# Casting FFN weights over the first three passes, table steps one tile apart, mixer steps every seven blocks

## The chip, the cores and the metric

One program runs on all eight cores of one Trainium2 chip. Each pair of cores works on one of four sequences; each core owns half of its 4096 tokens for queries and outputs, and computes keys, values and the first feed-forward block for all 4096. There is no traffic between cores. The time is device microseconds of the slowest core.

## The reference, cut to what matters

```python
x = x + 0.5 * swiglu(rms_norm(x, ffn1_norm), w_gate, w_up, w_down)       # stage A
proj = rms_norm(x, mix_norm) @ w_in                                       # stage A
c_q_in, c_kv_in, k_r, u = split(proj)
y_mla = mla_mixer(...)       # causal attention, 4 heads                   # stage C
y_ssm = s5_mixer(u, ...)     # complex diagonal state-space scan            # tables in A, scan in C
x = x + concat(norm(y_mla), norm(y_ssm)) @ w_o                            # stage D
x = x + memory_cross_attention(...)                                       # stage D
x = x + 0.5 * swiglu(rms_norm(x, ffn2_norm), ...)                         # stage D
```

D_MODEL is 1024, D_FF 2752, the mixer has 32 groups of 16 channels with 64 complex states.

## The kernel before

**Stage A** (`a_pe`, `a_act`, `a_dve`, `a_pool`, `a_sp`) makes eight passes over 512 tokens each. A pass has 22 gate/up tiles f (`gu`: 8 matmuls for gate, 8 for up, each 128x512) and 8 down tiles d (22 matmuls each). All engines walk one hand-written list, `order_a`, in which the side work of earlier tokens hangs on the tiles: projections, key and query norms of pass p-1 (`post_sides`), and in passes 2 to 5 the tables of one quarter of the state-space mixer (`table_sides`, 64 channels of every group of 4 x 4, quarter c in pass c+2). Gate tile f waits for the product `act` of tile f-2; a sigmoid-gated product needs ScalarE's `sil` (line 377) and VectorE's multiply (line 389).

Weights of this feed-forward arrive as f32. In pass 0 GpSimd's queue (q0 in the profile) casts each tile into a ring of 6 (`wgu`, 512 KB in bf16) or 3 (`wd`, 704 KB) buffers, SyncE's queue (q1) stores each cast tile back to DRAM as bf16 (`wguB`, `wdB`), and passes 1 to 7 load those copies over q1. A buffer is free again when its matmuls are done and, in pass 0, its store has landed. The other projection weights (`w_in`, `w_ukv`, `w_uq`, 3.9 MB together as bf16) follow on q0 after the last `wd` tile; the memory's `wkv` (2.1 MB) stands near the front of the queue. The second feed-forward's weights are cast DRAM to DRAM in 30 pieces (`cast2`), six in each of passes 1 to 5.

The tables: `t_dt` (tile 7), `t_red` (8), coefficients (9 and 14), powers in blocks of four (10 to 13 and 15 to 18), rotation and FIR taps (19, 20). In each of these steps VectorE computes, and ScalarE's part (an exp or sin, or a copy to bf16, lines 768 to 796) stands in the same tile's place in the list: ScalarE waits there for VectorE's result, and only then goes to `sil` of the next tile, for which VectorE's next product waits. `load_tables` brings the quarter's constants (`mixc`) at tile 6; `store_tables` stores the results at tile 21, and VectorE's `ckvn` waits for the stores.

**Stage C** runs 160 attention blocks n (16, 32, 48 and 64 for the four query groups m) in PE's order: scores of n+1, values of n, then the mixer's items of `mixer_sides` for n. Per quarter c there are four `z` (input product), `scan`, `turn` (rotation), and eight `y` (output product). `z`, `y` and the attention's norm share PSUM bank 7. Quarter c begins at block CB[c] = 22, 52, 82, 112; its `z`, `scan`, `turn` are packed two blocks apart and its `y` follow at CB+9, +11, ... +23. SyncE's queue carries all loads and stores of stage C in program order (`c_sp`): `load_first` (inputs of `z`), `load_second` (17 transfers, inputs of `y`), and `store_y`, 64 transfers of 16 KB from the tile `yev`. VectorE writes `y` of quarter c into `yev` (line 1622) and waits before the first one for all 64 transfers of quarter c-1. `load_q(m+1)` is issued when the loop of `c_sp` is at the first block of group m.

**Stage D** (second feed-forward, cross attention) is not touched.

Of the kernel before, what the change touches and what calls it, by code (L numbers as in the profile page):

```python
# [41 lines left out]
CB = [22, 52, 82, 112]  # L42
# [83 lines left out]
def table_sides(c):  # L126

    out = {7: [("t_dt", c)], 8: [("t_red", c)], 9: [("t_coef", c, "i")], 10: [("t_pow", c, "i", 0)], 11: [("t_pow", c, "i", 1)],
           12: [("t_pow", c, "i", 2)], 13: [("t_pow", c, "i", 3)], 14: [("t_coef", c, "o")], 15: [("t_pow", c, "o", 0)],
           16: [("t_pow", c, "o", 1)], 17: [("t_pow", c, "o", 2)], 18: [("t_pow", c, "o", 3)], 19: [("t_fir", c), ("t_rot", c)], 20: [("t_strip", c)]}  # L130
    return out


def mixer_sides():

    out = {}
    for c in range(4):
        for q4 in range(4):
            out.setdefault(CB[c] + 2 * q4, []).append(("z", c, q4))
            out.setdefault(CB[c] + 2 * q4 + 1, []).append(("scan", c, q4))  # L140
            out.setdefault(CB[c] + 2 * q4 + 2, []).append(("turn", c, q4))
        for g in range(8):
            out.setdefault(CB[c] + 9 + 2 * g, []).append(("y", c, g))
    return out


def order_a():
    out = [("sq1", 0, k) for k in range(8)] + [("n1sum", 0), ("h", 0)]
    piece = 0
    for c in range(8):  # L150
# [8 lines left out]
        for f in range(NF):  # L159
# [84 lines left out]
def emit(nc, known, stack):  # L244
# [155 lines left out]
    def load_wgu(e, w, sc, i):  # L400
# [4 lines left out]
        if i >= NS:  # L405
            w.wait_ge(*w.at("up", 8 * sc + (i - NS) // NF, (i - NS) % NF))
            if sc == 0 and i - NS < NF:
                w.wait_ge(*w.at("wgu_st", i - NS))
# [4 lines left out]
    def load_wd(e, w, sc, i):  # L413
        p, d = 8 * sc + i // 8, i % 8
        s = i % 3
        if i >= 3:
            w.wait_ge(*w.at("down", 8 * sc + (i - 3) // 8, (i - 3) % 8))
            if sc == 0 and i - 3 < 8:
                w.wait_ge(*w.at("wd_st", i - 3))
# [110 lines left out]
    def a_pe(e, w):  # L530
        hs = F["hs"]
        for it in order_a():
# [85 lines left out]
            elif kind == "t_fir":  # L618
                b = bank_pe(w, it)
                w.wait_ge(*w.at("bm", c))  # L620
                w.wait_ge(*w.at("ca", c, 4))
# [37 lines left out]
    def a_act(e, w):  # L659
        hs = F["hs"]  # L660
        for it in order_a():
# [76 lines left out]
            elif kind == "kn":  # L738
                h = it[2]
                w.wait_ge(*w.at(*it, "p"))  # L740
                if c:
                    w.wait_ge(*w.at("ksum", c - 1, h, "ss"))
                e.activation(out=knsq[:, h, :], in_=bank(it), func=AF.Square).then_inc(*ACs.up("knsq", c, h))
# [8 lines left out]
            elif kind == "q":  # L752
# [1374 lines left out]
```

## Time and profile before

| | |
|---|---|
| median of 3 runs | 2742.78 us (2734.0 to 2864.98) |
| the profiled execution | 2740.41 us, its span on core 7 2738.9 us |
| the eight cores' spans | 2716.4 to 2738.9 us, mean granted clock 0.905 to 0.913 |
| busy | PE 2223.0 us (81%), VectorE 1076.7 (39%), ScalarE 894.0 (33%), GpSimd 202.0 (7%) |
| stage A | 0 to 1501 us; pass 0 begins its matmuls at 30.1, pass 1 at 221.3, pass 7 at 1279.7 |
| stage C | attention from 1520.8 to 1950 us |
| stage D | 1950 us to the end |

The page gives 40 slices of the span; in the first three the DMA engines are 90% busy and more. The chain that ended last passes through matmuls for about half of the span. Rows further down are of core 7, the slowest; the stretches are passes 0, 1, 3 and 6, from first gate matmul to first gate matmul, and stage C from block 16 to its last block; a row of the timeline gives start, length, engine, line, operation, and in brackets how long the engine had been idle and what released it.

### The profile page before, as it was taken

The numbers are of one execution on the slowest core, as the hardware profiler recorded it, in microseconds if no ns is written. First come the engines' busy times: TensorE is split into PE (matmuls) and PEld (weight loads), VectorE is DVE, ScalarE is ACT, GpSimd is POOL, SyncE is SP. The second block draws the span as 40 slices with busy tenths as digits, with TensorE's granted clock in tenths as the row PEclk, the third lists the DMA queues.
The fourth block names the chain that finished last, engine by engine and source line by source line (L and its number), as shares of the span: only waits on it lengthen the run. The fifth ranks groups of instructions, "written<-read, shape, count | busy, mean of one in ns | idle before, by whom it ended". The sixth has DMA issues, their size and how long they took to land.

```text
span 2738.9 us, 30162 instructions; the slowest of 8 cores (2716.4 to 2738.9 us)
## 1 busy us (share of the span) xinstructions
PE 2223.0 (81%) x10004; PEld 914.6 (33%) x10004; DVE 1076.7 (39%) x2198; ACT 894.0 (33%) x1490; POOL 202.0 (7%) x296
## 2 busy tenths in 40 slices
PE   5767998797897987999995377888355998999997
PEld 2323433343342332444432122222021443444443
DVE  2112245546446355424234265543143344343421
ACT  2312343332332423334234243443333233332310
POOL 1100000000000000000000353320000000000000
PEclk9978999999999998999996679898677999999999
DMA  9989655464564655545321833321532335363352
GB/s 205 217 199 227 159 160 160 124 192 111 149 188 104 175 155 141 164 147 154 102 92 39 262 84 72 84 61 17 94 123 77 96 110 175 107 189 97 108 166 84
DMA packets 158919, 367.68 MB, mean 134 GB/s; under 512 B 62896, under 2 KB 78896, under 8 KB 156464
## 3 DMA queue, kind: packets, MB, share of 16 engines
q1 hardware_dynamic: 137520, 282.12, 35.3%
q0 software_dynamic: 21248, 83.64, 14.5%
q8 instruction: 83, 1.36, 0.2%
q14 instruction: 68, 0.56, 0.1%
HBM read 343.03 MB, written 84.53 MB: 156 GB/s over the span
## 4 chain that ended last, share of the span: by engine, by line
PE 49%; DVE 16%; DMA 13%; ACT 8%; SPq 6%; issue 6%; POOL 1%; DVEq 0%; ACTq 0%; POOLq 0%
PE ps L366 12%; PE ps L347 10%; PE ps L353 8%; SPq L1304 3%; DMA wguB<-wgu 3%; DMA wgu<-i_ffn_wgu 3%; PE ps L1752 2%; DMA wdB<-wd 2%; PE ps L1419 2%; PE ps L1395 2%; DVE hs L920 1%; DVE act L389 1%; DMA mixc<-i_mixc 1%; SPq L1329 1%; ACT sil L377 1%
## 5 line engine op out<-in xcount | busy, mean ns | idle before, releaser
L347 PE MATMUL ps<-hbf,wgu 128*128 128x512 bf16 x1408 | 360.6, 402 | 109.6 <-DVE act L389 80.1
L366 PE MATMUL ps<-act,wd 128*128 128x512 bf16 (+1 forms) x1408 | 330.2, 387 | 24.1 <-DMA wd<-i_ffn_wd 24.1
L353 PE MATMUL ps<-hbf,wgu 128*128 128x512 bf16 x1344 | 326.3, 387 | 0.0
L389 DVE TENSOR_TENSOR act<-ps,sil 128x512 bf16<-128x512 f32 (+1 forms) x176 | 121.5, 690 | 412.0 <-PE ps L353 227.1
L347 PEld LDWEIGHTS ps<-hbf,wgu 128*128 128x128 bf16 x1408 | 139.6, 102 | 300.5 <-issue 175.7
L1511 ACT ACTIVATE PT<-ps 128x1024 bf16<-128x1024 f32 (+3 forms) x160 | 142.9, 894 | 265.0 <-PE ps L1398 264.8
L366 PEld LDWEIGHTS ps<-act,wd 128*128 128x128 bf16 (+1 forms) x1408 | 138.1, 99 | 215.1 <-issue 70.6
L353 PEld LDWEIGHTS ps<-hbf,wgu 128*128 128x128 bf16 x1344 | 134.4, 100 | 168.8 <-issue 24.7
L347 PE MATMUL ps<-hbf_d,wgu_d 128*128 128x512 bf16 x704 | 172.1, 389 | 14.8 <-DVE hbf_d L1919 14.8
L377 ACT ACTIVATE sil<-ps 128x512 f32<-128x512 f32 (+1 forms) x176 | 104.2, 592 | 187.5 <-PE ps L347 182.8
L366 PE MATMUL ps<-act_d,wd_d 128*128 128x512 bf16 x704 | 160.1, 380 | 0.0
L353 PE MATMUL ps<-hbf_d,wgu_d 128*128 128x512 bf16 x672 | 159.5, 380 | 0.0
L389 DVE TENSOR_TENSOR act_d<-ps,sil_d 128x512 bf16<-128x512 f32 x88 | 60.8, 697 | 205.8 <-PE ps L353 160.8
L673 ACT ACTIVATE hs<-xs 128x512 bf16<-128x512 f32 x64 | 40.3, 629 | 297.8 <-DVE xs L394 297.8
L1395 PE MATMUL ps<-Qa,Ka 128*128 128x512 bf16 (+3 forms) x320 | 96.5, 387 | 49.0 <-DMA Va<-VD 27.2
L1419 PE MATMUL ps<-PT,Va 128*128 128x512 bf16 (+3 forms) x320 | 94.7, 380 | 45.6 <-DVE PT L1567 20.2
L394 DVE SCALAR_TENSOR_TENSOR xs<-ps,xs 128x512 f32<-128x512 f32 x64 | 44.2, 691 | 184.1 <-PE ps L366 183.7
L347 PEld LDWEIGHTS ps<-hbf_d,wgu_d 128*128 128x128 bf16 x704 | 70.3, 100 | 103.3 <-issue 26.4
L366 PEld LDWEIGHTS ps<-act_d,wd_d 128*128 128x128 bf16 x704 | 67.6, 98 | 93.3 <-issue 17.6
L353 PEld LDWEIGHTS ps<-hbf_d,wgu_d 128*128 128x128 bf16 x672 | 66.0, 98 | 80.3 <-issue 2.3
L1837 ACT ACTIVATE hs_d<-xs_d 128x512 bf16<-128x512 f32 x64 | 40.3, 630 | 160.5 <-DVE xs_d L1907 160.5
L1752 PE MATMUL ps<-ycat,w_o 128*128 128x512 bf16 x256 | 67.3, 416 | 26.9 <-DVE ycat L1896 26.9
(307 smaller groups left out, 2654.1 us busy)
## 6 DMA issues: line engine op xcount, KB each, us to landing
wgu<-wguB SPq DMA_DIRECT2D x147, 512.0 KB, 4.2
wgu_d<-wguB SPq DMA_DIRECT2D x84, 512.0 KB, 3.6
wd<-wdB SPq DMA_DIRECT2D x56, 704.0 KB, 4.7
wd_d<-wdB SPq DMA_DIRECT2D x32, 704.0 KB, 4.2
xs<-i_xT SPq DMA_DIRECT2D x8, 2048.0 KB, 12.3
wgu<-i_ffn_wgu POOLq DMA_DIRECT2D x21, 512.0 KB, 18.3
wguB<-wgu SPq DMA_DIRECT2D x21, 512.0 KB, 16.6
wguB<-i_ffn_wgu POOLq DMA_DIRECT2D x21, 512.0 KB, 7.3
```

What stands on the lines that cost most here:

```text
L347: i = e.matmul(pg, lhsT=wt[:, k, 0:128], rhs=F["hbf"][:, k, :], start=k == 0, stop=k == 7)
L353: i = e.matmul(pu, lhsT=wt[:, k, 128:256], rhs=F["hbf"][:, k, :], start=k == 0, stop=k == 7)
L366: i = e.matmul(P[d % 4], lhsT=F["wd"][0:fs, s, f, :], rhs=F["act"][0:fs, f, :], start=f == 0, stop=f == NF - 1)
L377: e.activation(out=F["sil"][0:fs, f % 2, :], in_=P[2 * f % 4][0:fs, :], func=AF.Silu).then_inc(*ACs.up("sil", p, f))
L389: e.tensor_tensor(out=F["act"][0:fs, f, :], in0=up, in1=F["sil"][0:fs, f % 2, :], op=ALU.mult).then_inc(*DVs.up("act", p, f))
L394: e.scalar_tensor_tensor(out=x[:, d, :], in0=P[d % 4], scalar=0.5, in1=x[:, d, :], op0=ALU.mult, op1=ALU.add).then_inc(*DVs.up("res", p, d))
L673: e.activation(out=hs[:, d, :], in_=F["xs"][c % 2][:, d, :], func=AF.Square).then_inc(*ACs.up("sqx", c, d))
L1304: e.dma_start(out=yD[c, :, :, m, t, k, :].rearrange("g h j -> h g j"), in_=yev[16 * k:16 * k + 16, :, t, 32 * m:32 * m + 32]).then_inc(*dm ...
L1395: e.matmul(P[b + z][:, c0:512], lhsT=Ka[:, kb // 4, 2 * hp + z, ks], rhs=Qa[:, m % 2, 2 * hp + z, c0:512], start=True, stop=False)
L1419: e.matmul(P[4 + z][:, c0:512], lhsT=Va[:, kb, h * 128:(h + 1) * 128], rhs=PT[:, s, z, c0:512], start=i == 0, stop=i == ln - 1)
L1511: e.activation(out=PT[:, n % 4, :, c0:512], in_=PS[:, b:b + 2, c0:512], func=AF.Exp, scale=SCALE).then_inc(*ACs.up("exp", n))
L1752: i = e.matmul(b, lhsT=w_o[:, k, d * 128:(d + 1) * 128], rhs=ycat[:, k, :], start=k == 0, stop=k == 7)
```

## The change

1. **Weights.** Tiles are loaded from f32 with a cast in passes 0 and 1, and the odd tiles in pass 2 too. Nothing is stored in pass 0; even tiles are stored in pass 1, odd ones in pass 2. GpSimd's list now issues each cast load right after the gate/up or down tile whose buffer it takes. `w_in`, `w_ukv`, `w_uq` are issued at tile 19 of pass 0, ahead of pass 0's `wd` tiles 3 to 7. `cast2` runs in passes 3 to 7.
2. **Tables.** ScalarE's part of each step becomes an item of its own (`a_dt`, `a_lam`, `a_pow`, `a_rot`) one tile after VectorE's; steps are cut smaller and begin at tile 3; `mixc` is loaded at tile 1. The waits that protect shared buffers move from `ckvn` to `kn`, `kno`, `q` and `qo`.
3. **Mixer.** CB is 20, 49, 78, 107; quarter index q4 has its `z`, `scan`, `turn` and two `y` at +0, +2, +4, +6, +8 of CB+7*q4. `load_first` moves to CB[c-1]+22, `load_second` and `store_y` of the quarter before to CB[c]+1, and `load_q(1)` to the second of the key and value chunks. `turns` of a quarter wait turn by turn.

```diff
-CB = [22, 52, 82, 112]
+CB = [20, 49, 78, 107]
@@ table_sides
-    out = {7: [("t_dt", c)], 8: [("t_red", c)], 9: [("t_coef", c, "i")], 10: [("t_pow", c, "i", 0)], 11: [("t_pow", c, "i", 1)],
-           12: [("t_pow", c, "i", 2)], 13: [("t_pow", c, "i", 3)], 14: [("t_coef", c, "o")], 15: [("t_pow", c, "o", 0)],
-           16: [("t_pow", c, "o", 1)], 17: [("t_pow", c, "o", 2)], 18: [("t_pow", c, "o", 3)], 19: [("t_fir", c), ("t_rot", c)], 20: [("t_strip", c)]}
+    out = {3: [("a_dt", c)], 4: [("t_red", c, "i")], 5: [("t_red", c, "o"), ("a_lam", c, "i")],
+           6: [("t_coef", c, "i", 0), ("a_lam", c, "o")], 7: [("t_coef", c, "i", 1)], 8: [("t_coef", c, "i", 2)]}
+    for i, (s, b) in enumerate([("i", -1), ("i", 0), ("i", 1), ("i", 2), ("i", 3)]):
+        out.setdefault(9 + i, []).append(("t_pow", c, s, b))
+        if b >= 0:
+            out.setdefault(10 + i, []).append(("a_pow", c, s, b))
+    out.setdefault(14, []).extend([("t_coef", c, "o", 0), ("t_coef", c, "o", 1)])
+    out.setdefault(15, []).extend([("t_coef", c, "o", 2), ("t_pow", c, "o", -1)])
+    for b in range(4):
+        out.setdefault(16 + b, []).append(("t_pow", c, "o", b))
+        out.setdefault(17 + b, []).append(("a_pow", c, "o", b))
+    out.setdefault(20, []).append(("t_rot", c))
+    out.setdefault(21, []).extend([("a_rot", c), ("t_fir", c), ("t_strip", c)])
@@ mixer_sides
-            out.setdefault(CB[c] + 2 * q4, []).append(("z", c, q4))
-            out.setdefault(CB[c] + 2 * q4 + 1, []).append(("scan", c, q4))
-            out.setdefault(CB[c] + 2 * q4 + 2, []).append(("turn", c, q4))
-        for g in range(8):
-            out.setdefault(CB[c] + 9 + 2 * g, []).append(("y", c, g))
+            b = CB[c] + 7 * q4
+            for d, it in ((0, ("z", c, q4)), (2, ("scan", c, q4)), (4, ("turn", c, q4)), (6, ("y", c, 2 * q4)), (8, ("y", c, 2 * q4 + 1))):
+                out.setdefault(b + d, []).append(it)
+def from_f32(p, i):
+    return p < 2 or p == 2 and i % 2 == 1
+def stored_in(i):
+    return 1 + i % 2
@@ a_sp
-                if p == 0:
+                if p == stored_in(f):
...
-                if i + NS >= NF and i + NS < 8 * NF:
+                if i + NS < 8 * NF and not from_f32((i + NS) // NF, (i + NS) % NF):
                     load_wgu(e, w, 0, i + NS)
...
-                if f == 6 and 2 <= p < 6:
+                if f == 1 and 2 <= p < 6:
                     load_tables(e, w, p - 2)
@@ a_pool
             if kind == "gu":
+                i = c * NF + it[2] + NS
+                if i < 8 * NF and from_f32(i // NF, i % NF):
+                    load_wgu(e, w, 0, i)
+                if c == 0 and it[2] == 8:
+                    for d in range(3):
+                        load_wd(e, w, 0, d)
+                if c == 0 and it[2] == 19:
...
+                    e.dma_start(out=w_in[:, :, :], in_=W["w_in"].rearrange("p (k f) -> p k f", k=8)).then_inc(*dma["win_in"].up("w_in"))
...
@@ c_sp
             if c == 1:
                 load_un(e, w, 0)
+                load_q(e, w, 1)
...
-            if i == 0 and hp == 0 and m < 3:
+            if i == 0 and hp == 0 and 1 <= m < 3:
                 load_q(e, w, m + 1)
...
-                if c and n == CB[c - 1] + 9:
+                if c and n == CB[c - 1] + 22:
                     load_first(e, w, c)
-                if c and n == CB[c] - 4:
+                if c and n == CB[c] + 1:
                     load_second(e, w, c)
                     store_y(e, w, c - 1)
```

## Rows read from the trace of the kernel before

**Rows 1.** The page, part 4: the chain that ended last, by line

```profile
PE ps L366 12%; PE ps L347 10%; PE ps L353 8%; SPq L1304 3%; DMA wguB<-wgu 3%; DMA wgu<-i_ffn_wgu 3%; PE ps L1752 2%; DMA wdB<-wd 2%; PE ps L1419 2%; PE ps L1395 2%; DVE hs L920 1%; DVE act L389 1%; DMA mixc<-i_mixc 1%; SPq L1329 1%; ACT sil L377 1%
```

**Rows 2.** Stretches: length, busy PE, PEld, DVE, ACT, POOL; clock, DMA share, GB/s

```profile
30.10:221.30 191.20, 139.73 (x588) 58.66 (x588) 30.55 (x49) 48.02 (x75) 14.27 (x27) 0.87 0.96 206
221.30:388.40 167.10, 147.16 (x674) 65.73 (x674) 52.57 (x86) 51.02 (x91) 5.89 (x10) 0.94 0.69 179
...
570.20:754.50 184.30, 155.40 (x688) 66.89 (x687) 94.61 (x263) 62.76 (x125) 7.67 (x13) 0.94 0.54 150
...
1125.80:1279.70 153.90, 147.49 (x680) 66.19 (x679) 56.62 (x96) 54.09 (x98) 4.42 (x7) 0.98 0.51 152
...
1578.90:1941.60 362.70, 302.53 (x1520) 89.20 (x1520) 178.96 (x362) 157.13 (x190) 95.89 (x125) 0.89 0.29 60
```

**Rows 3.** DMA queues in pass 0 (30 to 221 us): packets, MB, share

```profile
q0 software_dynamic: 4140, 17.77, 62.6%
q1 hardware_dynamic: 5166, 21.52, 32.9%
```

**Rows 4.** The same view of pass 2 (388 to 570 us), q0

```profile
q0 software_dynamic: 1776, 6.42, 13.9%
```

**Rows 5.** The chain in order of time, pass 1: start, length, what

```profile
253.77 7.80 DMA posi<-i_pos
```

**Rows 6.** Timeline of VectorE in pass 3, tiles 14 to 20

```profile
660.04 0.16 DVE L842 TENSOR_TENSOR t_aro<-t_deco,t_rco 128x4 f32<-128x4 f32 x1
...
666.94 0.63 DVE L389 TENSOR_TENSOR act<-ps,sil 128x512 bf16<-128x512 f32 x1
...
670.20 0.29 DVE L878 TENSOR_TENSOR V<-V,AP 128x128 f32<-128x128 f32 x1
...
678.63 0.69 DVE L389 TENSOR_TENSOR act<-ps,sil 128x512 bf16<-128x512 f32 x1 [1.92 <-ACT sil L377]
679.43 0.43 DVE L878 TENSOR_TENSOR V<-V,AP 128x256 f32<-128x256 f32 x1
...
683.65 0.69 DVE L389 TENSOR_TENSOR act<-ps,sil 128x512 bf16<-128x512 f32 x1 [1.92 <-ACT sil L377]
...
689.54 0.69 DVE L389 TENSOR_TENSOR act<-ps,sil 128x512 bf16<-128x512 f32 x1 [1.60 <-ACT sil L377]
...
694.70 0.23 DVE L827 TENSOR_SCALAR V<-V 128x128 f32<-128x128 f32 x1
```

**Rows 7.** Timeline of ScalarE in pass 3, tiles 7 and 17

```profile
618.05 1.28 ACT L768 ACT_TABLE_LOAD   x1 [3.33 <-DMA mixc<-i_mixc]
619.35 0.26 ACT L768 ACTIVATE t_dti<-mixc 128x64 f32<-128x64 f32 x1
...
681.82 0.72 ACT L790 ACTIVATE CAb<-V 128x256 bf16<-128x256 f32 x2 [3.29 <-DVE V L884]
```

**Rows 8.** Timeline of PE in pass 6, tile 20 to the first down tile

```profile
1218.58 1.89 PE L347 MATMUL ps<-hbf,wgu 128*128 128x512 bf16 x8
...
1222.03 1.89 PE L347 MATMUL ps<-hbf,wgu 128*128 128x512 bf16 x8
...
1227.05 3.19 PE L366 MATMUL ps<-act,wd 128*128 128x512 bf16 x14
```

**Rows 9.** Timeline of PE in stage C, block 16

```profile
1578.94 1.01 PE L1395 MATMUL ps<-Qa,Ka 128*128 128x512 bf16 x2 [21.84 <-DMA QRa<-QrD]
```

**Rows 10.** Timeline of SyncE's queue in stage C, blocks 48 to 64

```profile
1669.05 7.53 SPq L1329 DMA_DIRECT2D TZ<-stripD  x16
...
1677.15 31.07 SPq L1304 DMA_DIRECT2D yD<-yev  x64
```

**Rows 11.** Line 1304, the stores of yev: issue times, who waited, landing

```profile
L1304 SPq DMA_DIRECT2D yD<-yev x256: 303/428/1727, 1677.2 to 1934.0; - x128
...
  DVE yev L1622: 23.3, 3
...
DMA to landing us min/median/max: 1.6/1.7/3.5
```

More of the change, by code:

```diff
@@ L406, in load_wgu @@
             w.wait_ge(*w.at("up", 8 * sc + (i - NS) // NF, (i - NS) % NF))
-            if sc == 0 and i - NS < NF:
-                w.wait_ge(*w.at("wgu_st", i - NS))
+            if sc == 0 and (i - NS) // NF == stored_in((i - NS) % NF):
+                w.wait_ge(*w.at("wgu_st", (i - NS) % NF))
+        if sc == 0 and from_f32(p, f):
+            e.dma_start(out=F["wgu"][:, s, 0:n], in_=wgu_d[0][:, c0:c0 + n]).then_inc(*dma["wgu_cast%d" % s].up("wgu", p, f))
+            return
         if sc == 0:
@@ L417, in load_wd @@
             w.wait_ge(*w.at("down", 8 * sc + (i - 3) // 8, (i - 3) % 8))
[L418 to L419 removed]
+            if sc == 0 and (i - 3) // 8 == stored_in((i - 3) % 8):
+                w.wait_ge(*w.at("wd_st", (i - 3) % 8))
+        if sc == 0 and from_f32(p, d):
+            e.dma_start(out=F["wd"][:, s, :, :], in_=wd_d[0][:, d, :].rearrange("p (f c) -> p f c", c=128)
+                        ).then_inc(*dma["wd_cast%d" % s].up("wd", p, d))
+            return
         if sc == 0:
@@ L1001, in a_dve @@
                     w.wait_ge(*w.at("st_q", c - 1))
+                if 1 <= c < 5:
+                    for k in ends_t(c - 1):
+                        w.wait_ge(*w.at(*k))
                 w.wait_ge(*DVs.last())
@@ L1123, in a_sp @@
                 i = p * 8 + d
-                if p == 0:
-                    w.wait_ge(*w.at("wd", 0, d))
-                    e.dma_start(out=wdB[0][:, d, :].rearrange("p (f c) -> p f c", c=128), in_=F["wd"][:, d % 3, :, :]
-                                ).then_inc(*dma["wd_out%d" % (d % 3)].up("wd_st", d))
-                if i + 3 >= 8 and i + 3 < 64:
+                if p == stored_in(d):
+                    w.wait_ge(*w.at("wd", p, d))
+                    e.dma_start(out=wdB[0][:, d, :].rearrange("p (f c) -> p f c", c=128), in_=F["wd"][:, i % 3, :, :]
+                                ).then_inc(*dma["wd_out%d" % (i % 3)].up("wd_st", d))
+                if i + 3 < 64 and not from_f32((i + 3) // 8, (i + 3) % 8):
                     load_wd(e, w, 0, i + 3)
@@ L1191, in a_pool @@
             c = it[1] if len(it) > 1 else None
-            if kind == "st_own":
+            if kind == "gu":
+                i = c * NF + it[2] + NS
[5 more added lines that the diff above has]
+                if c == 0 and it[2] == 19:
+                    for k in ends_m:
+                        w.wait_ge(*w.at(*k))
+                    e.dma_start(out=w_in[:, :, :], in_=W["w_in"].rearrange("p (k f) -> p k f", k=8)).then_inc(*dma["win_in"].up("w_in"))
+                    e.dma_start(out=w_ukv[:, :, :], in_=W["w_ukv"].rearrange("p (k f) -> p k f", k=2)).then_inc(*dma["wukv_in"].up("w_ukv"))
+                    e.dma_start(out=w_uq[:, :, :], in_=W["w_uq"].rearrange("p (k f) -> p k f", k=3)).then_inc(*dma["wuq_in"].up("w_uq"))
+            elif kind == "down":
+                i = c * 8 + it[2] + 3
+                if i < 64 and from_f32(i // 8, i % 8):
+                    load_wd(e, w, 0, i)
+            elif kind == "st_own":
                 w.wait_ge(*w.at("res", c, 7))
```

195 lines of the change are left out of this document (93 added, 102 removed).

## The prediction, made before the run

> **What bounds the kernel now.** I read the page first. Its chain of waits [rows 1] is spread: matmuls of the feed-forward, then transfers of its weights (`wguB<-wgu`, `wgu<-i_ffn_wgu`, `wdB<-wd`), the y stores (line 1304) and the constants `mixc`. No engine is full throughout, so each edit has to be priced in its own stage. I therefore cut the span at the first gate matmul of each pass [rows 2].
>
> The reader should see four different limits there. Pass 0 takes 191.2 us with DMA at 0.96: it waits for transfers. Pass 1 takes 167.1. Passes 2 to 5, which carry tables, run from 388.4 to 1125.8: 737.4 us, 184.4 each, with DMA and VectorE at about half. Pass 6 has the same feed-forward and projections and no tables: 153.9 us, PE busy for 147.5 of them. It is the yardstick. In stage C from block 16 on, PE is busy for 302.5 of 362.7 us, at a clock of 0.89.
>
> **Part 1, the weights.** Removed from pass 0: 17 MB of stores. The price of a cast: in pass 0 q0, nearly all casts, took 62.6% of 191.2 us for 17.77 MB of output, 6.7 us per MB with all 16 engines; q1 took 32.9% for 21.52 MB, 2.9 us per MB [rows 2, 3]. In pass 2, with less company, q0 moved 6.42 MB in 13.9% of 182 us, 25.3 us [rows 4]; 3.15 MB of it are six `cast2` tiles, the other 3.3 MB plain stores, 9.6 us at 2.9, which leaves 5.0 us per MB for a cast. So 5.0 to 6.7, by how crowded the engines are. Pass 0 afterwards is casts with little beside them; I take 5.8, in the middle.
>
> Until the last `wd` tile of pass 0 has landed, q0 now carries `wkv` 2.1 MB, 22 gate/up tiles 11.3, eight down tiles 5.8, the projection weights 3.9 (now ahead of down tiles 3 to 7) and the first six tiles of pass 1, 3.1: 26.2 MB, 152 us. q1 adds x twice, the memory and three stores, 7.2 MB, 21 us. With 4 us of start and 5 for the last down tile, pass 1 begins near 182 us instead of 221.3: **-39**. At 5.0 it would be 161, but there PE takes over (30.1 plus its 139.7 us of work is 170); at 6.7, 206. Bounds -51 and -15.
>
> The Trainium skill (DMA: Bandwidth & Descriptors, section Bandwidth) puts the HBM limit of one NeuronCore at about 358 GB/s. A cast reads four bytes for the two counted here, so by that page 1 MB costs about 5.6 us, an estimate, and pass 1 would begin about 5 us earlier than I say; the two rows lie on either side of it.
>
> Pass 1 loses a wait: the position load was issued only at 253.77, 32 us into the pass, and the chain goes through it [rows 5], because SyncE, in order, had first to wait for the stores of the last `wd` tiles. Afterwards SyncE has nothing to wait for in pass 0. PE alone would need pass 6's 153.9. DMA in pass 1: 16 MB of casts, 94 us; 7 MB of stores, 3 MB of bf16 loads for pass 2, x and the other results 5.4, 15.4 MB, 45 us: 139 of 154 us. Hidden by the ring of six, but with little room: 158, **-9**. Bounds: 154 and 182, if tiles run short as in the first rival. Pass 2 gets 6 MB of casts and 8 MB of stores in place of loads, about 110 us of 160: nothing. `cast2` in passes 6 and 7 lifts their DMA from 0.51 to about 0.6: **+2**. On GpSimd's queue the stores of K, V and Q stand between casts, but no cast is due within six tiles of them.
>
> **Part 2, the tables.** A table pass costs 30.5 us more than pass 6. VectorE is busy for 38 us more [rows 2], which its idle time would hold. But between two products it waits 1.92 us for `sil` [rows 6], and ScalarE had waited 3.29 us for VectorE's powers before it could go on to `sil` [rows 7]. They take turns: 683.65 - 678.63 = 5.02 us per tile, where PE needs 1222.03 - 1218.58 = 3.45 [rows 6, 8]. The change breaks the circle: the copy of block b stands a tile later, behind `sil`.
>
> VectorE's own work becomes the limit from tile 13 on [rows 6]. Product and gap 0.8 (678.63 to 679.43), hand-over 0.1, powers 683.65 - 1.92 - 679.43 = 2.3: tiles 13, 16, 17, 18 take 3.2 each, 12.8. Tiles 14 and 15 hold the whole output coefficient step, 666.94 - 660.04 = 6.9, the first powers, from 0.7 after 666.94 to 670.20, 2.5, and two products, 1.8: 11.2. Tile 19 has the 16th power on top: its step ended at 689.54 - 1.60 = 687.94, begun 0.8 after the product of 683.65: 3.5, with the product 4.4. Tile 20, the rotation, ran from 690.34 to 694.93; less 0.6 of waiting for ScalarE inside, 4.0, with the product 4.9. Sum 33.3 us.
>
> Behind it come two sines 0.7, a square 0.6 and the sum of squares on PE 1.9 before the first down tile: 36.5 us from the end of up 13. In pass 6 this stretch is 6 x 3.45 + (1227.05 - 1218.58) = 29.2 [rows 8]. VectorE costs 7.3 more, and PE's restart about 1.6, for after a wait its matmuls run at half clock (1.01 us for two in [rows 9]). With 1 us at the front a table pass takes 164, four take 656: **-81**. Bounds: 154, no loss, -121; 175, if half of the turn-taking stays, -37.
>
> At the front ScalarE gets two further pairs of table loads of 1.28 us [rows 7]. Its steps at tiles 3, 5 and 6 come to 2.9, 3.4 and 3.3 us, in tiles that carry projections beside their 3.45; `sil` slips by up to 3 us, which the two-tile slack of gate f takes up. `mixc`, late by 3.33 us at tile 7, is issued five tiles earlier and needed four tiles earlier, with a DMA no busier.
>
> The Trainium skill (ScalarE: Activation LUTs, section What ACT_TABLE_LOAD costs) says that each switch of set costs about 1.28 us and a drain of 1.38 more. The trace agrees on the load; its next activation starts 1.30 us after the load did, so no drain shows behind it. By the page ScalarE would spend 8 us more at the front of each pass, and my +1 would be about +4.
>
> **Part 3, the mixer.** Gain: block 16 waited 21.84 us for the queries of group 1 [rows 9], which stood behind `load_second` in SyncE's order. They now go out after the second K/V chunk: **-22**. The first `z` moves to block 20; its inputs stood ahead of those queries before, so it may wait a few microseconds at worst.
>
> Loss: `store_y`. Its 64 transfers occupy SyncE for 31.07 us, and the `load_second` ahead of it for 8.0 [rows 10]; the last takes 1.7 to land [rows 11]. VectorE's first `y` of quarter c waits for all 64 of quarter c-1. Before, the last `y` and this one lay 16 blocks apart (CB+23 to CB+39), and still VectorE waited 23.3 us in three times [rows 11]. Now the last `y` is at CB[c] and the next first one at CB[c]+6. SyncE may start only after the last `y`: 1.0 + 8.0 + 31.1 + 1.7 = 41.8 us until `yev` is free. Until VectorE gets there, seven blocks pass, at 302.5 / 144 = 2.1 us of PE's work each [rows 2] less some that ran at half clock: 14 us. VectorE stands for 28 us, and behind it bank 7 (so PE's next `z`, one block later) and the masks. Three times 28 is 84, with 3 each at half clock: **+93**. Off come the old waits, 23.3 and about 10 of half clock: **-33**. PE's idle time here is 60.2 us [rows 2]; of what these waits leave I give 13 to the packed `z`, `scan`, `turn`, which are now spread, less 5 for the `z` that follows the last `y` at once on bank 7: **-8** (bounds 0 and -25). Stage C: -22 + 93 - 33 - 8 = **+30**.
>
> **Sum.** -39 - 9 + 2 - 81 + 30 = -97. Against the profiled execution, 2740.4 us (span 2738.9 and 1.5 around it), 2643. The median before, 2742.8, is 2.4 above that execution; I leave the forecast at 2643.
>
> **Rivals.**
> - *Crowded casts.* At 6.7 us per MB pass 1 begins at 206 (24 more), and in pass 1 the DMA sum is 107 + 45 = 152, so tiles run short in its fast second half: 180 (22 more). 2689. For it: that was the price in pass 0. Against: the stores that crowded it are gone from there. 0.15.
> - *Table passes stay at 175,* because ScalarE's front slips through or some step still waits on the other engine: +44, 2687. Against: no wait in VectorE's new order asks for anything of the same tile. 0.12.
> - *The y stores do not bite,* as they would if they landed in time: stage C at -63, 2550. The old waits at 16 blocks' distance speak against it. 0.05.
> - *Slower.* If SyncE issued a y store in 1.0 us instead of 0.43 (line 1304 shows single ones of 1.73), `store_y` would take 65 us, 34 more at each of three quarters, 102 in all: 2745. That is the point from which it decides. But the 64 took 31.07 beside all the traffic of stage C: 0.04.
> - *Forecast,* 2605 to 2675: 0.64.
>
> **Numbers.** The range takes in the forecast and both cases near 2688: 2595 to 2695, 0.8 with their own spread. A measurement of this kernel tells about 2% from no change, 55 us, so the border is 2688. Faster: the forecast, the third rival, half of the first two, 0.64 + 0.05 + 0.13 = 0.82. Within 2%: 0.14. Slower: 0.04.
>
> **What would show it.** Pass 1's first gate near 182 us, DMA above 0.9 before it. Passes 2 to 5 at 164, VectorE without gaps from tile 13 to 20, ScalarE not waiting for powers. Block 16 without a DMA wait. Three idle stretches of PE of 27 us, at blocks 56, 85 and 114, with VectorE waiting for `yD<-yev` 28 us each. The forecast is wrong if these are missing, or if q0 needs clearly more or less than 5.8 us per MB in pass 0.

## The result: 2637.4 us, 3.6% less, and where it went

The changed kernel took 2637.4 us (median of 4 runs, 2634.5 to 2639.7), the kernel before beside it 2734.0 us (3 runs, 2730.1 to 2742.8). In some runs of any kernel the cores of one die or of both show a lower granted clock and the time is some per cent longer; such runs, here one of 2865.0 us of the kernel before, are left out of all times below. The ratio is 0.964, 95% interval 0.9609 to 0.9671: faster. Predicted were 2643, range 2595 to 2695.

In the profiled execution core 7 is again the slowest: span 2634.9 us, before 2738.9. Cut at the same points as in the prediction, the 104.0 us between them are these. The last column is the difference of the same stretch on the mean of the eight cores, each cut at its own matmuls:

| stretch, core 7 | before | after | difference | predicted | mean of 8 cores |
|---|---|---|---|---|---|
| start of pass 1 | 221.3 | 198.5 | -22.8 | -39 | -22.8 |
| pass 1 | 167.1 | 151.3 | -15.8 | -9 | -19.5 |
| passes 2 to 5, the tables | 737.4 | 648.8 | -88.6 | -81 | -86.8 |
| pass 6 | 153.9 | 152.7 | -1.2 | +2, with pass 7 | -0.7 |
| pass 7 to the first score of stage C | 241.1 | 235.9 | -5.2 | | -3.5 |
| stage C, blocks 0 to 16 | 58.1 | 39.8 | -18.3 | -22 | -18.3 |
| stage C, blocks 16 to 159 | 357.1 | 408.0 | +50.9 | +52 | +49.4 |
| the rest | 802.8 | 799.9 | -2.9 | 0 | -0.7 |

The rows of the same stretches after, as in [rows 2] (length, busy PE, PEld, DVE, ACT, POOL; clock, DMA share, GB/s): pass 0, 1, 2, 4, 6, and stage C from block 16 to 159:

```profile
30.00:198.50 168.50, 132.13 (x588) 58.26 (x588) 30.45 (x49) 48.06 (x75) 18.52 (x35) 0.87 0.98 165
198.50:349.80 151.30, 144.66 (x675) 65.34 (x675) 52.39 (x86) 51.50 (x91) 16.52 (x30) 0.99 0.90 190
349.80:511.60 161.80, 147.91 (x688) 66.15 (x686) 93.94 (x263) 68.82 (x129) 10.21 (x18) 0.97 0.74 204
673.80:835.60 161.80, 148.01 (x688) 66.22 (x687) 94.10 (x263) 68.82 (x129) 7.67 (x13) 0.97 0.59 171
998.60:1151.30 152.70, 145.45 (x680) 65.69 (x679) 56.59 (x96) 54.15 (x98) 7.50 (x13) 0.99 0.59 170
1427.00:1835.00 408.00, 298.26 (x1511) 88.72 (x1509) 184.63 (x360) 153.41 (x185) 113.76 (x147) 0.84 0.28 61
```

A table pass is 22 us shorter, although VectorE has the same work as before and ScalarE 6 us more (68.8 for 62.8, most of it four further table loads): PE waits less, and its granted clock rises from 0.94 to 0.97. It is still 9.1 us longer than pass 6. Pass 1 is even shorter than pass 6, at a DMA share of 0.90. In stage C PE is busy for as long as before, in 51 us more.

VectorE's chain in a table pass, pass 3: its products of tiles 13 and 21, and ScalarE's copy of the powers:

```profile
583.04 0.69 DVE L407 TENSOR_TENSOR act<-ps,sil 128x512 bf16<-128x512 f32 x1
616.33 0.69 DVE L407 TENSOR_TENSOR act<-ps,sil 64x512 bf16<-64x512 f32 x1
606.85 0.72 ACT L822 ACTIVATE CAb<-V 128x256 bf16<-128x256 f32 x2 [0.94 <-DVE V L920]
```

From product 13 to product 21 it is 33.3 us, the sum of the prediction to the tenth. ScalarE still waits for powers, 0.9 us in place of 3.3, but none of these products waits for `sil`.

The weights' chain has moved with them. The page's chain by line, as in [rows 1], and the queues from 0 to 198.5 us:

```profile
PE ps L384 13%; PE ps L365 12%; PE ps L371 11%; SPq L1340 3%; PE ps L1788 2%; PE ps L1455 2%; PE ps L1431 2%; PE ps L592 2%; DMA wd<-i_ffn_wd 2%; DVE hs L956 2%; DMA wgu<-i_ffn_wgu 2%; PE ps L1459 1%; PE ps L1434 1%; DMA wguB<-wgu 1%; DMA xqf<-yD 1%
```

```profile
q0 software_dynamic: 5987, 27.41, 85.5%
q1 hardware_dynamic: 1152, 7.20, 11.4%
```

`mixc` and `wdB<-wd` are gone from this line and `wguB<-wgu` fell from 3% to 1%; the casts remain, and `SPq L1340`, the issue of the y stores, holds 3% as L1304 did. q0 needed 0.855 x 198.5 = 169.7 us for 27.41 MB, 6.19 us per MB.

Stage C. The first fence has PE's three long idle stretches, at blocks 58, 87 and 116, the second SyncE's queue ahead of them (rows as in [rows 10]), the third what VectorE waited for in stage C (us in total, times, longest), where [rows 11] had 23.3:

```profile
1560.31 1.86 PE L1442 MATMUL ps<-ysq,ones_bf 128*128 128x512 bf16 x4 [23.89 <-DVE yev L1662]
1659.35 1.06 PE L1493 MATMUL ps<-U,L1T 128*64 128x256 bf16 x8 [23.50 <-DVE yev L1662]
1751.35 1.06 PE L1493 MATMUL ps<-U,L1T 128*64 128x256 bf16 x8 [26.04 <-DVE yev L1662]
```

```profile
1514.92 7.39 SPq L1365 DMA_DIRECT2D TZ<-stripD  x16
1522.88 34.93 SPq L1340 DMA_DIRECT2D yD<-yev  x64
1615.50 9.00 SPq L1365 DMA_DIRECT2D TZ<-stripD  x16
1625.08 31.77 SPq L1340 DMA_DIRECT2D yD<-yev  x64
```

```profile
DVE yev L1658 <- DMA yD<-yev: 81.7, 3, 30.6
```

From the start of the TZ loads to the last store's issue pass 1557.81 - 1514.92 = 42.9 us, and PE goes on at 1560.3. Its idle stretch is what this chain lasts longer than the blocks in between, and both lengths have to be looked at when it shrinks or does not.

### The profile page after: what moved, and what is told of

Read it like the earlier page. It is cut to its first block, busy times and chain, and to the rows that moved or that the text cites. A ratio compares the mean times of both kernels' runs of the same rounds, so it can differ in the third digit from the quotient of the medians.

```text
span 2634.9 us, 30209 instructions; the slowest of 8 cores (2610.4 to 2634.9 us)
## 1 busy us (share of the span) xinstructions
PE 2182.4 (83%) x10004; PEld 910.5 (35%) x10004; DVE 1081.3 (41%) x2198; ACT 919.5 (35%) x1506; POOL 229.0 (9%) x341
## 4 chain that ended last, share of the span: by engine, by line
PE 60%; DVE 15%; DMA 7%; ACT 7%; issue 5%; SPq 4%; DVEq 0%; ACTq 0%; POOL 0%; POOLq 0%
PE ps L384 13%; PE ps L365 12%; PE ps L371 11%; SPq L1340 3%; PE ps L1788 2%; PE ps L1455 2%; PE ps L1431 2%; PE ps L592 2%; DMA wd<-i_ffn_wd 2%; DVE hs L956 2%; DMA wgu<-i_ffn_wgu 2%; PE ps L1459 1%; PE ps L1434 1%; DMA wguB<-wgu 1%; DMA xqf<-yD 1%
## 5 line engine op out<-in xcount | busy, mean ns | idle before, releaser
L365 PE MATMUL ps<-hbf,wgu 128*128 128x512 bf16 x1408 | 338.9, 384 | 22.3 <-DVE act L407 7.5
L371 PE MATMUL ps<-hbf,wgu 128*128 128x512 bf16 x1344 | 320.6, 382 | 0.0
L371 PEld LDWEIGHTS ps<-hbf_d,wgu_d 128*128 128x128 bf16 x672 | 66.5, 99 | 81.7 <-issue 4.2
L395 ACT ACTIVATE sil_d<-ps 128x512 f32<-128x512 f32 x88 | 52.5, 596 | 101.6 <-PE ps L365 99.5
```

Source lines behind the costliest of these rows:

```text
L365: i = e.matmul(pg, lhsT=wt[:, k, 0:128], rhs=F["hbf"][:, k, :], start=k == 0, stop=k == 7)
L371: i = e.matmul(pu, lhsT=wt[:, k, 128:256], rhs=F["hbf"][:, k, :], start=k == 0, stop=k == 7)
L395: e.activation(out=F["sil"][0:fs, f % 2, :], in_=P[2 * f % 4][0:fs, :], func=AF.Silu).then_inc(*ACs.up("sil", p, f))
```

## The experiments

Times are medians. The mean of the eight cores' spans over the same runs stands beside them, as the slowest core alone swings by 10 us and more between executions. (Changed kernel: mean 2626.5.) The experiments ran in four rounds; the kernel before took 2736 us beside the first four, 2737 beside the next four, 2742 beside the three after them and 2754 beside the last, so a few us between kernels of different rounds say nothing.

| kernel | us | ratio to before, 95% | mean of cores |
|---|---|---|---|
| weights alone | 2707 | 0.9887, 0.9843 to 0.993 | 2689 |
| tables alone | 2646 and 2653 | none, two runs | 2638 |
| mixer's spacing alone | 2776 and 2788 | 1.0169, 1.0129 to 1.0209 | 2770 |
| all but the spacing | 2608 | 0.9549, 0.9498 to 0.960 | 2590 |
| 16 y stores for 64 | 2611 | 0.9544, 0.9522 to 0.9566 | 2600 |
| sines behind the sum | 2629 | 0.9608, 0.9593 to 0.9624 | 2620 |
| two casts in pass 1 | 2637 | 0.9638, 0.9622 to 0.9653 | 2627 |
| copy in eighths | 2637 | 0.9638, 0.9622 to 0.9653 | 2627 |
| chunks apart | 2628 | 0.9592, 0.9566 to 0.9618 | 2616 |
| y stores on two queues | 2608 and 2614 | none, two runs | 2599 |
| joined | 2578 | 0.9403, 0.9389 to 0.9417 | 2567 |
| joined, 24 and 40 | 2581 | 0.9378, 0.9315 to 0.9442 | 2565 |

The first is 1.1% below the kernel before and the third 1.7% above it, both by more than their intervals and less than 2%.

### The parts alone

Each of the first three is the kernel before with one part of the diff; the fourth is the changed kernel without one, but with its early `load_q`. The mixer's part is this:

```
-CB = [22, 52, 82, 112]
+CB = [20, 49, 78, 107]
...
+            b = CB[c] + 7 * q4
+            for d, it in ((0, ("z", c, q4)), (2, ("scan", c, q4)), (4, ("turn", c, q4)), (6, ("y", c, 2 * q4)), (8, ("y", c, 2 * q4 + 1))):
```

Weights alone:

> The weight part alone (casts of the first sixteenth's sources in passes 0 to 2, stores a pass later, the second half's copies from pass 3 on) in the kernel before. Theory: it gives what the starts of passes 1 and 2 gave in the whole change, 221.3 to 198.5 us (-23) and 167.1 to 151.2 us in pass 1 (-16), and nothing in passes 2 to 5 but a microsecond or two: 2738 - 39 = about 2699, with pass 1 beginning near 198. Rival, by the working of the prediction: casts at 5.8 us per MB, pass 1 beginning at 182, -48 in all: 2690. Second rival: the gain of pass 1 is given back in pass 2, where half the casts now fall beside the tables (pass 2 longer than 184 us): about 2720.

Passes 0 to 3 on core 7:

```profile
30.00:194.60 164.60, 128.63 (x586) 57.21 (x584) 30.46 (x49) 48.07 (x75) 18.51 (x35) 0.89 1.00 167
194.60:342.70 148.10, 142.88 (x674) 64.92 (x674) 52.34 (x86) 51.51 (x91) 16.51 (x30) 1.00 0.95 195
342.70:533.30 190.60, 158.00 (x687) 67.55 (x685) 94.55 (x263) 62.83 (x125) 10.19 (x18) 0.93 0.66 173
533.30:715.30 182.00, 153.19 (x688) 66.32 (x686) 94.56 (x263) 62.92 (x125) 7.64 (x13) 0.95 0.54 152
```

Passes 0 and 1 gave more than the theory asked for: pass 2 begins at 342.7 where it began at 388.4. Pass 2 gives a part of it back, 190.6 us beside 182.0 for the next one. Most of that lies among its down tiles, which take 57.4 us on the mean of the cores beside 51 to 52 in passes 3 to 5. There VectorE's `ckvn` waits for the table stores, which land late in a pass with more transfers, and PE waits for `ckvn`, 5.2 us beside 2.4:

```profile
DVE ckvn L984 <- DMA stripD<-strip: 5.5, 1, 5.5
```

The late `mixc` costs little beside it: up to up tile 13 the pass is 1.1 us longer than the next one. So about half of the second rival holds: alone this part is worth some 30 us. With the tables' part in place, which takes the wait for these stores off `ckvn`, it is worth the whole 39 and more: pass 3 begins at 511.6 us in the changed kernel and at 552.0 with the tables alone.

Tables alone:

> The table part alone (ScalarE's pieces a gate tile later, steps cut smaller, last sines and turns late) in the kernel before. Theory: the four table passes fall to 161 to 163 us each without any help of the weights, -22 each, -88: about 2650. Rival: part of it came from the second half's copies having left passes 1 and 2; then the passes 2 and 3 stay some 3 to 5 us longer than 162 and the time is 2660 or more. In either case passes 0 and 1 stay at 221 and 167 us and stage C as before.

Pass 1 as before (166.8), the four table passes 163.5, 163.7, 161.7 and 163.0 us. The part stands by itself; passes 2 and 3 are 1.5 to 1.7 us above those of the whole change, less than the rival's 3 to 5.

Mixer's spacing alone:

> The mixer's turns and outputs every seven blocks alone, without the earlier load of q, in the kernel before. Theory: three stalls of VectorE and TensorE of 24 to 26 us behind the stores of yev, less some 3 us of smaller waits that go: stage C's blocks 16 to 159 take 408 us in place of 357, +51: about 2789. Rival: the stalls only take what stage C would lose later anyway, and spacing gives back 20 us and more: under 2770. The wait at block 16 for the load of q (22 us) stays in both.

```profile
1699.29 1.01 PE L1404 MATMUL ps<-ysq,ones_bf 128*128 128x512 bf16 x2 [24.13 <-DVE yev L1624]
1796.56 0.85 PE L1455 MATMUL ps<-U,L1T 128*64 128x256 bf16 x6 [23.13 <-DVE yev L1624]
1891.39 0.85 PE L1455 MATMUL ps<-U,L1T 128*64 128x256 bf16 x6 [24.55 <-DVE yev L1624]
```

This one is a loss by itself, 38 to 50 us, with the same three stretches. Stage C from block 16 on took 401.3 us on core 7, and on the mean of the cores 45 us more than before.

All but the spacing:

> The changed kernel with the mixer's steps put back as before (turns every two blocks, outputs from the ninth on), the earlier load of q kept. Theory: the parts add up, so the three stalls go and the rest stays: 2637 - 51 = about 2586. Rival: the waits that the old places had (a stall of 23 us for yev among them) come back larger because the load of q no longer delays the blocks: 2600 to 2615.

Core 7 shows 358.8 us from block 16 to 159 in place of 408.0, and the mean of the cores 358.4 in place of 405.0: all of the stall. Yet the time fell by 29 us only and missed the theory's 2586; by its number the rival is met, 2600 to 2615, though not by its reason. The mean of the cores fell by 36, since passes 0 and 1 were longer on other cores (core 4: 170.0 and 160.4 us, in the changed kernel 166.0 and 148.1). The edit does not touch them: in core 4's pass 1 PE had the same work and the same short waits, at a granted clock of 0.91 in place of 1.00. The weights' kernel shows the same on the same core (160.5 us, 0.91). Why the clock was lower there is open.

### What the stall is made of

16 stores for 64: `yev` is laid out `[128, 2, 8, 128]`, `yD` has its two channel dimensions exchanged, and quarter m no longer needs a transfer of its own.

```
+        for k in range(8):
+            for t in range(2):
+                e.dma_start(out=yD[c, :, :, :, t, k, :].rearrange("h g m j -> h (g m) j"),
+                            in_=yev[16 * k:16 * k + 16, t, :, :].rearrange("p g (m j) -> p (g m) j", j=32))...
```

> The changed kernel with yev laid out half by half, so that 16 stores carry what 64 carried (the same pieces of 128 bytes and the same bytes; only the issues fall). Theory: the three gaps of TensorE (23.9, 23.5, 26.0 us) are the time that SyncE needs to issue 64 stores at some 0.53 us behind 16 loads of TZ; with 16 stores it is done 25 us earlier, and the gaps fall to 0 to 2 us: -70, about 2567. Rival 1: the landing of the pieces is what lasts, not the issue; then the gaps stay above 15 us: above 2600. Rival 2: the stall only covers others behind it (loads of U or L1T come late once the blocks run on): the gaps go, but the blocks elsewhere grow, 2590.

```profile
1522.06 18.02 SPq L1339 DMA_DIRECT2D yD<-yev  x16
...
1607.36 13.93 SPq L1339 DMA_DIRECT2D yD<-yev  x16
```

```profile
1544.06 1.01 PE L1441 MATMUL ps<-ysq,ones_bf 128*128 128x512 bf16 x2 [10.74 <-DVE yev L1661]
1624.78 0.82 PE L1492 MATMUL ps<-U,L1T 128*64 128x256 bf16 x5 [6.87 <-DVE yev L1661]
1699.99 0.85 PE L1492 MATMUL ps<-U,L1T 128*64 128x256 bf16 x6 [9.62 <-DVE yev L1661]
```

SyncE was held for 18.0 and 13.9 us in place of 34.9 and 31.8. An issue of four times the pieces took 0.9 to 1.1 us, so the count of issues is not all that lasts. The stretches shrank with SyncE's time, 23.9 to 10.7, 23.5 to 6.9, 26.0 to 9.6 us, and blocks 16 to 159 took 362.1 us, 46 less. Only 26 of it reached the end: from block 159 on the kernel took 26 us more on core 7 (825.7 us) and 23 more on the mean of the cores. There lies the first load of those rows, now from the exchanged layout. ScalarE's waits for `xqf` in stage D, first the changed kernel:

```profile
  ACT L1849: 45.3, 2
```

```profile
  ACT L1848: 68.4, 2
```

The Trainium skill (DMA: Bandwidth & Descriptors, section "Why a DMA increments its semaphore by 16 and not by 1") says that a transfer is split over the largest number of DMA engines up to 16 that divides the outermost dimension of both sides; here that went from 128 rows to 8. The trace agrees: the semaphore of these loads counts 16 landings for each of them in the changed kernel, and 8 in this one, after one write at the issue. The first four, 1 MB together, had landed 43.9 us after the first was issued, in the changed kernel 26.5.

Two queues: SyncE issues k = 0 to 4, GpSimd k = 5 to 7 after its turns, with a semaphore of their own, for which VectorE waits too.

```
+            store_y(e, w, c, range(5, 8), "y_out2", "y_st2")
...
+                w.wait_ge(*w.at("y_st2", c - 1))
```

> The changed kernel with 24 of the 64 stores of yev issued by GpSimd and 40 by SyncE. Theory (the issue is what lasts): SyncE is done after 9 + 21 = 30 us in place of 44, GpSimd's 24 take 17 to 24 us beside it: each gap falls by 14 us, 24 to 10: about 2595, and stage D's first pass stays at 182 us. Rival: GpSimd's issues cost 1.5 us and more each, or the stores land no sooner: gaps above 18 us, 2620 or more.

The stretches fell to 17.1, 16.2 and 14.9 us, 7 to 11 each and not 14, stage C from block 16 on to 375.8 us, stage D's first pass stayed at 182.3. GpSimd's issues were no dearer:

```profile
1518.40 12.51 POOL L1340 DMA_DIRECT2D yD<-yev  x24 [4.71 <-DVE yev L1664]
...
1605.80 12.56 POOL L1340 DMA_DIRECT2D yD<-yev  x24 [5.67 <-DVE yev L1664]
```

That is 0.52 us each. Between the theory and its rival. The chain did shrink by 11 to 13 us, about what 24 issues cost: from the first TZ load to PE's going on it lasted 32.6, 33.0 and 31.1 us in place of 45.4, 43.9 and 42.0 us. But in the first two rounds the blocks in between took 6.0 and 3.5 us less too. GpSimd's copy of `un` (see below) had run beside them in the changed kernel; here it comes after GpSimd's stores, at 1530.9 and 1618.4 us, and falls for the most part into the stretch itself.

Chunks apart:

```
-CB = [20, 49, 78, 107]
+CB = [20, 53, 86, 119]
...
-                if c and n == CB[c] + 1:
+                if c and n == CB[c - 1] + 30:
```

> The changed kernel with its chunks' steps beginning at blocks 20, 53, 86 and 119 in place of 20, 49, 78 and 107, the stores of yev and the loads of TZ issued as soon as before: four more blocks (at some 2.1 us) lie between the last output of a chunk and the first of the next. Theory: the stall is what the stores (44 us from the last output on, with the TZ loads ahead of them) last longer than the blocks between, so each of the three gaps shrinks by 8 to 9 us, 24 to 15: about 2612. Rival: the later end of the last chunk's outputs (block 148 in place of 136) costs what is gained: 2630.

```profile
1567.06 0.85 PE L1493 MATMUL ps<-U,L1T 128*64 128x256 bf16 x6 [15.85 <-DVE yev L1662]
1662.24 0.64 PE L1493 MATMUL ps<-U,L1T 128*64 128x256 bf16 x4 [23.71 <-DVE yev L1662]
1756.42 0.85 PE L1493 MATMUL ps<-U,L1T 128*64 128x256 bf16 x6 [23.29 <-DVE yev L1662]
```

A miss in two of three. The first stretch shrank by 8.0 us as reckoned, the second not at all. From the first TZ load to the second stretch's start it is 20.0 us here for 11 blocks and was 20.4 in the changed kernel for 7: there block 80 alone had taken 9.2 beside GpSimd's copy of `un` (below), with 4.8 us of PE waiting and slow matmuls behind it. With the chunks moved the copy holds PE for 2.2 us only, and the wait for the stores took up what was freed. For the third stretch the 11 blocks took 18.0 us where 7 had taken 15.9: 1.6 us each, not the 2.1 of the reckoning. All in all 9 us in the time, and from block 16 to 159 15 us on the mean of the cores.

### What else was disputed

Sines behind the sum:

```
-    out.setdefault(21, []).extend([("a_rot", c), ("t_fir", c), ("t_strip", c)])
+    out.setdefault(21, []).extend([("t_fir", c), ("t_strip", c)])
...
             out += [("n1sum", c + 1), ("h", c + 1)]
+            if tables:
+                out.append(("a_rot", c - 2))
```

> The changed kernel with ScalarE's last two sines of a table pass behind the sum of squares and the norm of the next pass (and the store of their result last of SyncE's table stores). Theory: the last square of the next pass no longer waits for VectorE's chain, TensorE's sum of squares starts at the end of the gates (idle 5.2 us gone, and at the full clock 1.9 in place of 3.6 us): -5 to -6 us in each of four passes, -22: about 2615. Rival: VectorE is serially full there (the last product of the gates at 616.3 us comes after the chain), so the down tiles wait for that product instead and only 1 to 2 us a pass come back: about 2631.

PE at the end of pass 3 and at its first side work among the down tiles, first the changed kernel, then this one:

```profile
617.66 3.57 PE L567 MATMUL ps<-hs,ones_bf 128*128 128x512 bf16 x8 [5.19 <-ACT hs L706]
621.02 6.01 PE L384 MATMUL ps<-act,wd 128*128 128x512 bf16 x22
...
633.81 1.02 PE L610 MATMUL ps<-ckvn,w_ukv 128*128 128x512 bf16 x4 [1.05 <-DVE ckvn L1000]
```

```profile
606.19 1.89 PE L569 MATMUL ps<-hs,ones_bf 128*128 128x512 bf16 x8 [1.17 <-ACT hs L708]
607.91 5.01 PE L386 MATMUL ps<-act,wd 128*128 128x512 bf16 x22
...
622.07 1.51 PE L612 MATMUL ps<-ckvn,w_ukv 128*128 128x512 bf16 x4 [3.42 <-DVE ckvn L1002]
```

The theory was right at its place: the idle 5.2 us and the half clock are gone, and the down tiles begin 3.2 to 5.6 us after the last gate in place of 8.9 to 9.9, 20 us in four passes. But VectorE has not caught up: its norm of the next pass now runs beside the down tiles, `ckvn` comes late, and the down stretch grew from 50.3 to 53.4 us. Net 9.5 us on core 7, 7 to 8 in the times.

Two casts in pass 1:

```
+                if c == 1 and it[2] == 6:
                     e.dma_start(out=w_ukv[:, :, :], ...
```

> The changed kernel with the casts of w_ukv and w_uq (1.3 MB of output) issued in pass 1 in place of pass 0. Theory (pass 0 is bound by the volume of its casts at some 6.2 us per MB): pass 0 is 8 us shorter (pass 1 begins at 190), pass 1 has room for them and stays at 148 to 151: about 2629. Rival (pass 0 waits for the order of its queue, not for volume): pass 0 changes by under 3 us, or pass 1 grows by what pass 0 loses: 2634 to 2640.

```profile
30.00:190.70 160.70, 129.46 (x587) 57.55 (x586) 30.46 (x49) 48.03 (x75) 17.46 (x33) 0.90 0.97 162
190.70:348.90 158.20, 145.56 (x675) 64.93 (x675) 52.41 (x86) 51.47 (x91) 17.59 (x32) 0.99 0.92 192
```

Both halves are seen. 1.3 MB less cast in pass 0 took 7.8 us from it, 6.0 us per MB: pass 0 is bound by volume. And pass 1 gave them back, 7 us: PE waited there for cast gate/up tiles, 3.6 to 7.4 us on each of the eight cores, and on none of them in the changed kernel. There is no room left in pass 1, so the time is unchanged.

Copy in eighths:

```
-        e.tensor_copy(out=ud[:, :, :], in_=un[...]...
+        for i in range(8):
+            e.tensor_copy(out=ud[:, 2 * i:2 * i + 2, :], in_=un[...][:, 2 * i:2 * i + 2, :])...
```

> The changed kernel with GpSimd's copy of un to ud (7.5 to 7.7 us, four times) cut into eight of about 0.95 us. Theory: a VectorE operation on SBUF alone in bf16 or f32 cannot start (or end) while that copy runs: it took 7.1, 7.7, 4.3 and 4.5 us in place of 0.3 to 0.4, and the blocks 4, 28, 54 and 80 took 8.9, 12.0, 6.3 and 9.2 us in place of 2 to 4. With eight pieces such an operation waits for one piece at most: -20 us, about 2617, and none of them over 1.5 us. Rival: GpSimd takes the port again at once for the next piece and VectorE starves as before: 2637, durations as before.

The changed kernel first, the copy and VectorE beside it at block 28, then the kernel with eighths:

```profile
1449.71 7.71 POOL L1384 COPY ud<-un 128x4096 bf16<-128x4096 bf16 x1
```

```profile
1449.10 0.94 DVE L1647 TENSOR_TENSOR z<-Z,sinT 128x256 f32<-128x256 f32 x1
1449.97 7.73 DVE L1648 TENSOR_TENSOR z<-Z,sinT 128x256 f32<-128x256 f32 x1
```

```profile
1436.66 10.64 POOL L1385 COPY ud<-un 128x512 bf16<-128x512 bf16 x8
```

```profile
1436.05 0.94 DVE L1648 TENSOR_TENSOR z<-Z,sinT 128x256 f32<-128x256 f32 x1
1436.92 1.32 DVE L1649 TENSOR_TENSOR z<-Z,sinT 128x256 f32<-128x256 f32 x1
1438.35 1.13 DVE L1651 TENSOR_TENSOR X<-z 128x255 bf16<-128x255 f32 x1
```

The mechanism holds: VectorE and GpSimd now alternate, no VectorE operation beside the copies takes over 1.6 us (0.1 more than expected), though each of a row of them is longer than alone, and the first sixteen blocks take 31.3 us in place of 39.8. All cores show this: 30.4 to 33.0 us, in the changed kernel 38.0 to 39.8. Yet the time did not move. From block 16 on nothing is gained (409.6 us on core 7): the stretches behind the y stores grew to 24.7, 25.1 and 26.2 us, because SyncE's chain starts from the same output and ends when it ends, however fast the blocks between are. On the mean of the cores these blocks took 5.9 us more, and that took back the 7.1 gained ahead of them. The stretches hold 2.5 of it on core 7; the rest is open, and the two kernels with the same stage C as the changed one show 407 and 409 us there where it has 405.

### A version that beats both

Four edits joined: sines behind the sum, copy in eighths, chunks apart, stores on two queues.

> The changed kernel with four edits joined: the last sines behind the sum of squares (-8 us measured alone), the copy of un in eighths (nothing alone, but it took 8 us from stage C's first sixteen blocks), chunks 33 blocks apart, and the stores of yev on two queues. Theory: the three gaps vanish (-73), and the waits for the copy no longer hide in them (-8 to -20): 2637 - 8 - 73 - 8 = about 2548, down to 2536. Rival: other waits of VectorE grow as the blocks run closer (loads of U for the next chunk, turns of GpSimd): 2570.

2578.2 us, 59 below the changed kernel and 164 below the one before, which took 2742.5 beside it; blocks 16 to 159 took 351.0 us on core 7 and 358 to 364 on the others. The theory asked for 2548, its rival for 2570. The table passes gave their 8 and the first sixteen blocks theirs, 6.5 on the mean of the cores, and of the three stretches these are left:

```profile
1535.35 1.06 PE L1497 MATMUL ps<-U,L1T 128*64 128x256 bf16 x8 [5.02 <-DVE yev L1667]
1620.19 0.82 PE L1497 MATMUL ps<-U,L1T 128*64 128x256 bf16 x5 [10.97 <-DVE yev L1667]
1700.63 0.64 PE L1497 MATMUL ps<-U,L1T 128*64 128x256 bf16 x4 [11.76 <-DVE yev L1667]
```

With the issues dealt out the other way:

```
-            store_y(e, w, c, range(5, 8), "y_out2", "y_st2")
+            store_y(e, w, c, range(3, 8), "y_out2", "y_st2")
```

> As the joined kernel, but with 40 of the 64 stores of yev issued by GpSimd and 24 by SyncE (there it was 24 and 40; GpSimd's took 12.5 us for 24, so 0.52 us each, no more than SyncE's). Theory: SyncE is done 8 + 12.5 = 20.5 us after the last output and GpSimd after about 21 + 2 us, in place of 28 to 29 us, so the gaps of 5.0, 11.0 and 11.8 us fall by up to 8 us each, to 0, 3 and 4: -20, about 2558. Rival: GpSimd's copy of un and its stores to DRAM, now 8 us later, come into the path (the load of U), or the gaps hold through something else: 2570 to 2580.

The stretches: 5.0, 8.4 and 7.1 us, VectorE's wait for the stores 24.4 us in three where it was 33.2. That is 7 us less of stretches, a third of what was expected: GpSimd now issues for 20.8 us, as long as SyncE with its TZ loads, and both ends come at once. Blocks 16 to 159 took 347 to 351 us on all eight cores, 10 less on the mean. As a time it cannot be told from the kernel before it; pass 0 took 4 us more in this execution.

## Why the prediction came out right, and where it was off

The total of -97 is right: the profiled executions differ by 104, the medians by 97. Its terms are not all.

- **Pass 0, -39: mis-sized.** The step that failed is the price, 5.8 us per MB of cast output. 6.19 were needed (6.0 by moving 1.3 MB in the experiment), and by the end of pass 0 the queue had carried 27.4 MB and not 26.2: the sum left out two down tiles of pass 1 (1.4 MB) that are issued behind down tiles 5 and 6 of pass 0. The price makes 10 us of what q0 took longer, the volume 7. So q0 took 170 us where I had 152, and q1 0.114 x 198.5 = 23 us where I had 21: 193 of the 198.5 us, where I had 173 of 182. The price before, 6.7 us with 32.9% of q1 beside it [rows 3], was thus mostly the casts' own. By the Trainium skill's bandwidth figure (DMA: Bandwidth & Descriptors, section Bandwidth) 5.6 had been the estimate; pass 0, with DMA at 0.98 throughout, does not reach it, and the measurement decides.
- **Pass 1, -9: too small.** 151.3 us, not 158; the yardstick of 153.9 was not its floor. On four cores it took 148.1. The wait for the position load is gone, and PE's clock is 0.99.
- **Tables, -81: the mechanism holds, 2 us per pass too long.** 161.8 to 163.0 against 164. VectorE's 33.3 us from tile 13 to 21 are there. The front costs nothing where I had put 1 (up 13 ends 70.8 us after the first gate, 71.0 in pass 6), pass 6 is 1.2 shorter, and the excess over it, 9.1 us, lies where the prediction put it, between up 13 and the first down tile: 37.7 to 38.8 us, 36.5 and 1.6 for the restart were expected, 29.0 in pass 6. The rows of the sines' experiment show its end. The part alone gave the same.
- **`load_q`, -22: right.** 18.3; block 16 waits for no transfer any more.
- **The y stores, +93 - 33 - 8: right in kind, place and size.** 28 us of waiting three times were expected, 81.7 in three are there; PE's stretches are 23.9, 23.5 and 26.0, not 27, at blocks 58, 87 and 116, not 56, 85 and 114. The part alone costs 38 to 50 us, undone it gives back 49 from block 16 on, 47 on the mean of the cores. The 13 us allowed for the packed steps can't be told apart from GpSimd's copy, which I had not seen: it held VectorE already before.
- **`cast2` in passes 6 and 7, +2: wrong in sign,** by little: pass 6 became 1.2 us shorter. From pass 7 to the first score it is 5.2 less on core 7 and 3.5 on the mean of the cores, for which the prediction had no term; no run singles out why.

Of the rivals, crowded casts came true in pass 0 by 0.4 of 0.9 us per MB and not at all in pass 1; the others did not show. That the total came so close is in part luck: pass 0 missed by 16 us, and pass 1 and the tables gave 14 of them back.

## What to carry over

When a single buffer is emptied by many small transfers, the time from its last write to its next is a chain of issues on one queue, and work that is spread evenly in blocks can shorten the distance between the two: look at the gap between the last use of one round and the first of the next, not at the spacing inside a round. While such a chain bounds a stage, removing other waits between its ends gives nothing (copy in eighths, the second stretch of the chunks); remove them together. And two parts of a change may be worth more together than alone, when one makes transfers busier and the other takes a wait for transfers off the path. Before a few us of one core are called noise or gain, the same stretch on all eight cores tells which.

## What the runs showed of the hardware

- A bf16 copy of GpSimd from SBUF to SBUF (128x4096, 7.5 to 7.7 us) held VectorE's operations with inputs in SBUF: a product on f32 (7.73 us, its twin before it 0.94), masks on bf16 (7.1 and 4.5 us for 0.3, and 7.0 and 6.7 in the kernel before). All eight cores have such an operation of 7.7 to 8.0 us. Operations that read PSUM beside the same copies took their usual 0.4 to 0.7 us. The Trainium skill (SBUF — State Buffer, section "SBUF: two separate sides") describes this as a port pair shared by the two engines, held for a whole instruction; the trace agrees, and with pieces of an eighth (1.1 to 1.6 us each) nothing took over 1.6 us.
- A store of 512 pieces of 128 bytes held SyncE's queue for 0.9 to 1.1 us on average, one of 128 pieces for 0.50 to 0.55; from GpSimd the latter took 0.52 too.
- A load whose outermost dimension was 8 landed in 8 parts and not in 16, and 1 MB of such loads took 43.9 us for 26.5.
- Over the same work and the same waits, pass 1 took 148.1 us at a granted clock of 1.00 and 160.4 at 0.91.
- A cast cost 6.0 to 6.2 us per MB of output with hardly any other transfer beside it.
